# Up and down projections of a decoder layer: from three-part split matmuls to plain fp32 in column groups

### What is the reference?

```python
def causal_dwconv(x, w, b):                      # CONV_W = 3
    T = x.shape[1]
    xp = jnp.pad(x, ((0, 0), (CONV_W - 1, 0), (0, 0)))
    return sum(w[j] * xp[:, j:j + T] for j in range(CONV_W)) + b

def conv_ffn(h, w_up, conv_w, conv_b, w_down):   # w_up 1024 x 5632, w_down 2816 x 1024
    u = causal_dwconv(h @ w_up, conv_w, conv_b)
    g, val = jnp.split(u, 2, axis=-1)
    return (jax.nn.gelu(g, approximate=True) * val) @ w_down
...
        x = x + gate * rmsnorm(y, mix_post_g[l])
        shift, scale, gate = adaln(c, ffn_mod_w[l], ffn_mod_b[l])
        h = rmsnorm(x, ffn_pre_g[l]) * (1.0 + scale) + shift
        y = conv_ffn(h, ffn_w_up[l], ffn_conv_w[l], ffn_conv_b[l], ffn_w_down[l])
        x = x + gate * rmsnorm(y, ffn_post_g[l])
```

### What does the change do?

Up and down use their panels as they are, in plain fp32, and nothing of them is split: `top` and `low_part` of 33 panels, the split of `h2` and of the features go.

- **Up** is done in six units of two slabs (the last unit is one slab, its two 256-column halves side by side). The 64 own tokens of one slab take the PE columns 0 to 63, those of the other the columns 64 to 127 (`own_bank`). The halo is a block of 32 tokens (`GW`); its products take 32-column groups, one for each of two slabs and two k (`halo_bank`), so the sum over k comes out in two parts. ACT copies both banks out. `turn_step(t)` turns two blocks of 128 channels for both slabs at once and adds the halo's parts up with `halo_sum`. There are 11 steps, two for each unit but the last.
- **Down** puts columns 0 to 511 of y into the rows 0 to 63 of one bank and columns 512 to 1023 into the rows 64 to 127 (`slow`). The last norm works on that form; a small matmul with `twins` adds the two rows of a token.
- **Slots.** The five buffers of high parts become slots 10 to 14 once the last branch or out panel in them is used; with the eight old ones this makes 13 for up and down. The panels of a unit are loaded in the order in which it uses them.
- One broadcast of a gate row is dropped from the branch stage, and another is made in two halves of 64 rows.

The diff, cut to its core:

```diff
+UP_ORDER = [UP + 2 * j + half for u in range(UNITS) for half in range(2) for j in range(2 * u, min(2 * u + 2, 11))]
+LAST_SLOTS = [LATE_SLOTS[(UP - LATE + i) % RING_LATE] for i in range(RING_LATE)]
+for i in range(5):
+    LAST_SLOTS.insert(4 + 2 * i, HIGH_SLOTS + i)
...
-SPLIT = [PAN[name] + i for name, n in PANELS if name in ("u", "k", "v", "gkq", "gv", "branch", "out", "up", "down")
+SPLIT = [PAN[name] + i for name, n in PANELS if name in ("u", "k", "v", "gkq", "gv", "branch", "out")
...
+            elif p >= UP:
+                eng.wait_ge(up_used, 2 * ((p - UP) // 4) + (p - UP) % 2 + 1)
...
+                elif slot(p) >= HIGH_SLOTS:
+                    panel_free(sp, [q for q in SPLIT if high_slot(q) == slot(p) - HIGH_SLOTS][-1])
...
-            for i in range(2):
-                top(PAN["up"] + i)
             sqrt_table(0)
...
+            def up_copy(u):
+                act.wait_ge(up_used, 2 * u + 2)
+                if u >= 2:
+                    act.wait_ge(up_turned, 2 * u - 2)
+                width = BW if u < UNITS - 1 else BW // 2
+                copy(up_own[:, u % 2, 0:width], own_bank(u)[:, 0:width], up_copied)
+                copy(up_halo[:, u % 2, 0:width], halo_bank(u)[:, 0:width], up_copied, vblk[:, NM - NMO + 7:NM - NMO + 8])
...
-                tt_(ff[:, j % 2], gel[j % 2], cb[:, j % 2, 2:4], ALU.mult).then_inc(ff_whole, 1)
-                dve.wait_ge(ff_whole, j + 1)
-                dve.tensor_copy(ff_hi[:, pair], ff[:, j % 2]).then_inc(ff_top, 1)
-                dve.wait_ge(ff_top, j + 1)
-                tt_(ff_lo[:, pair], ff[:, j % 2], ff_hi[:, pair].bitcast(F32), ALU.subtract).then_inc(ff_ready, 1)
...
+            def up_half(u, half):
...
+                for kk in range(0, 4, 2):
+                    for k in (kk, kk + 1):
...
+                        for s in range(2):
+                            mm(own_bank(u)[OWN * s:OWN * s + OWN, 0:width], h2[:, 4 * half + k, P - OWN:P], w[s][:, k],
+                               half == k == 0, half == 1 and k == 3, skip_group_check=True)
+                    for s in range(2):
+                        for k in (kk, kk + 1):
+                            at = GW * (2 * s + k - kk)
+                            mm(halo_bank(u)[at:at + GW, 0:width], h2[:, 4 * half + k, P - OWN - GW:P - OWN], w[s][:, k],
+                               half == kk == 0, half == 1 and kk == 2, up_used if s and k == 3 else None,
+                               skip_group_check=True)
+            def turn_step(t):
...
+                for i, b in enumerate(blocks):
+                    m = slice(P * b, P * b + P)
+                    pe.transpose(turned(t)[:, i, :, 2:2 + OWN], up_own[:, u % 2, m],
+                                 ident.ap().rearrange("p (s t) -> p s t", s=2))
+                    mm(turned(t)[:, i, :, 0:2], up_halo[:, u % 2, m], halo_sum[:, :, :], True, True,
+                       up_turned if i else None, skip_group_check=True)
+            for u in range(UNITS):
+                for half in range(2):
+                    up_half(u, half)
+                    if u:
+                        turn_step(2 * u - 2 + half)
...
             for j in range(NF // 2):
-                panel_split(pe, PAN["down"] + j)
-                pe.wait_ge(ff_ready, j + 1)
+                panel_here(pe, DOWN + j)
+                pe.wait_ge(ff_ready, min(2 * (j // 2) + 2, 11))
                 for kk in range(2):
                     for c in range(2):
+                        mm(slow[OWN * c:OWN * c + OWN, :], ff[:, 2 * j + kk], panel(DOWN + j, D)[:, kk, BW * c:BW * c + BW],
+                           j == kk == 0, j == NF // 2 - 1 and kk == 1, down_used if kk and c else None,
+                           skip_group_check=True)
+                if j == 0:
+                    turn_step(2 * UNITS - 2)
```

More of the change, by code:

```diff
@@ L78 @@
 LATE_SLOTS = (0, 3, 4, 5, 6, 7, 1, 2)
+UP, DOWN = PAN["up"], PAN["down"]
+UNITS = 6
+UP_ORDER = [UP + 2 * j + half for u in range(UNITS) for half in range(2) for j in range(2 * u, min(2 * u + 2, 11))]
+LAST_LOADS = UP_ORDER + list(range(DOWN, PAN["end"]))
 MOD_SLABS = (0, 2, 1, 3)
@@ L116 @@
 LOW_BY_POOL = [p for p in SPLIT if PAN["gkq"] <= p < LATE or
-               p >= LATE and ((p - PAN["branch"]) % 2 if p < PAN["down"] else p - PAN["down"] in (1, 3, 5, 8))]
+               p >= LATE and (p - PAN["branch"]) % 2]
 LOW_BY_DVE = [p for p in SPLIT if p not in LOW_BY_POOL]
@@ L238, in build_program @@
         chunkmask = sb("chunkmask", [P, P])
-        halves = sb("halves", [P, OWN])
+        halo_sum = sb("halo_sum", [P, 2, 2])
         csil = sb("csil", [P, NK])
@@ L881, in _, with squares @@
                 top(PAN["out"] + 2 + i)
-            def squares(part, use, first):
+            def squares(use, first):
                 for i in range(2):
@@ L1376, in inverse_rms @@
                 st.settle()
-            def gated(part, n, row, m, done):
-                dve.wait_ge(y_sq, done)
-                tt_(ytmp[part, m], acc(n)[part, :], rows[part, row, m], ALU.mult).then_inc(acc_out[n % 4], 1)
-            def residual(part, use, first, base, dst, signal):
-                for c in range(2):
-                    m = slice(BW * c, BW * c + BW)
-                    acc_copied(dve, use + c)
-                    stt(dst[part, m], ytmp[part, m], stat[part, first + 4:first + 5], base[part, m], ALU.mult, ALU.add
-                        ).then_inc(signal, 1)
@@ L1390, in _, with gated @@
-            whole, last = slice(0, P), slice(0, OWN)
-            lows(PAN["up"], 1)
-            dve.wait_ge(xown_here, 16)
-            slow_copied(dve, SLOW["gates"] + 3)
-            inverse_rms(whole, 32, 0, (ACC["out"], 0))
-            residual(whole, ACC["out"], 32, xown, x1, x1_ready)
-            inverse_rms(whole, 40, 1)
+            def gated(c):
+                n, m = ACC["out"] + c, slice(BW * c, BW * c + BW)
+                dve.wait_ge(y_sq, c + 1)
+                tt_(ytmp[:, m], acc(n)[:, :], rows[:, 0, m], ALU.mult).then_inc(acc_out[n % 4], 1)
@@ L1397, in _ @@
+            dve.wait_ge(xown_here, 16)
+            slow_copied(dve, SLOW["gates"] + 1)
+            inverse_rms(32, 0, True)
+            for c in range(2):
+                m = slice(BW * c, BW * c + BW)
+                acc_copied(dve, ACC["out"] + c)
+                stt(x1[:, m], ytmp[:, m], stat[:, 36:37], xown[:, m], ALU.mult, ALU.add).then_inc(x1_ready, 1)
+            inverse_rms(40, 1)
             for i in range(2):
@@ new lines, in _ @@
+            for t in range(11 + 1):
+                if t < 11:
+                    conv(t)
+                if t:
+                    gated_product(t - 1)
+            slow_copied(dve, SLOW["gates"] + 2)
+            dve.wait_ge(x1_moved, 32)
+            dve.wait_ge(down_used, NF // 2)
+            dve.wait_ge(y_summed, 1)
+            ts(stat[:, 50:51], turned(0)[:, 0, 0, 0:1], 1.0 / D, EPS, ALU.mult, ALU.add).then_inc(y_var, 1)
+            dve.wait_ge(y_sq, 5)
+            st.do(tt_(y_gated, slow[:, :], rows_2, ALU.mult))
@@ L1935, in _ @@
                 for kk in range(2):
                     for c in range(2):
-                        k, n, m = 2 * j + kk, ACC["down"] + c, slice(BW * c, BW * c + BW)
-                        for wp in (1, 0) if k else (0, 1):
-                            end, read = k == NF - 1 and wp == 0, kk == c == 1 and wp == 0
-                            rws = slice(0, OWN if wp else P)
-                            mm(acc(n)[rws, :], ff_both[:, k, rws], w[wp][:, kk, m], k == 0 and wp == 0, end,
-                               acc_done if end else down_used if read else None, skip_group_check=True)
```

271 lines of the change are left out of this document (136 added, 135 removed), and 1 row of the table ACC.

### Where does the old version spend its time?

The page is one execution under the profiler, slowest core; times in us unless marked ns, Lnnn a source line. Parts: engine busy times, 40 slices in busy tenths (PEclk is TensorE's granted clock), DMA queues, the critical chain, the costliest instruction groups (busy, mean ns, idle before and its releaser), DMA issues.

```text
span 507.4 us, 5643 instructions; the slowest of 8 cores (494.4 to 507.4 us)
## 1 busy us (share of the span) xinstructions
PE 421.9 (83%) x2064; PEld 276.9 (55%) x2064; DVE 318.2 (63%) x615; ACT 235.5 (46%) x294; POOL 201.0 (40%) x131
## 2 busy tenths in 40 slices
PE   0549998939799959999779999999792989999765
PEld 0415676727577528666224545466472867777442
DVE  2699825992699949500220321357977699999992
ACT  5640445202531132713271556667274876667642
POOL 2690099450100044231300000036462899888740
PEclk9967999978989988999897999999886999999878
DMA  8997565690625594243999996454854589999800
GB/s 215 321 333 242 165 167 165 223 243 34 166 85 155 163 275 152 84 165 95 298 315 341 335 310 213 167 207 166 289 221 174 196 305 317 307 314 307 326 0 21
DMA packets 16635, 108.79 MB, mean 214 GB/s; under 512 B 2112, under 2 KB 2256, under 8 KB 4320
## 3 DMA queue, kind: packets, MB, share of 16 engines
q1 hardware_dynamic: 14560, 103.03, 61.6%
q0 software_dynamic: 1536, 4.48, 3.4%
q10 hardware_dynamic: 512, 0.94, 0.8%
HBM read 106.60 MB, written 1.57 MB: 213 GB/s over the span
## 4 chain that ended last, share of the span: by engine, by line
PE 48%; DVE 31%; DMA 11%; issue 4%; ACT 4%; SPq 1%; DVEq 0%; ACTq 0%
PE bank L1462 45%; DVE ring_r L467 7%; DMA h_lo<-panels 5%; DMA ring<-panels 4%; DVE r_s L1429 3%; PE bank L1577 2%; DVE r_s L1423 2%; DVE h_hi_r L467 2%; DVE h_lo_r L467 2%; DMA cols_sb<-cols 1%; ACT highs_r L609 1%; DVE h_lo_r L1084 1%; DVE r_tmp L959 1%; DVE r_tmp L956 1%; DVE r_tmp L957 1%
## 5 line engine op out<-in xcount | busy, mean ns | idle before, releaser
L467 POOL TENSOR_TENSOR ring_r<-ring,highs_r 128x2048 fp32r<-128x2048 f32 x9 | 48.1, 5345 | 99.1 <-ACT highs_r L609 99.1
L609 ACT ACTIVATE highs_r<-ring 128x2048 fp32r<-128x2048 f32 x20 | 38.2, 1909 | 26.7 <-DMA ring<-panels 14.8
L1462 PE MATMUL bank<-h_hi_r,highs_r 128*128 128x512 f32 x80 | 35.4, 442 | 13.3 <-DVE ring_r L467 8.3
L1462 PE MATMUL bank<-ring,r_s 128*128 128x512 f32 x80 | 39.5, 647 | 6.2 <-DMA ring<-panels 5.7
L1577 PE MATMUL bank<-ident,r 128*128 128x128 f32 x88 | 14.8, 317 | 23.7 <-DVE r L1010 16.2
L1462 PE MATMUL bank<-h_lo_r,highs_r 128*128 128x512 f32 x80 | 33.8, 422 | 0.0
L1462 PE MATMUL bank<-h_hi_r,ring_r 128*128 128x512 f32 x80 | 33.7, 422 | 0.0
L1462 PE MATMUL bank<-highs_r,r_u_r 128*128 128x512 f32 x80 | 27.8, 415 | 5.5 <-DVE ring_r L467 2.7
L1462 PEld LDWEIGHTS bank<-ring,r_s 128*128 128x128 f32 x80 | 15.8, 204 | 29.1 <-issue 20.4
L467 DVE TENSOR_TENSOR ring_r<-ring,highs_r 128x2048 fp32r<-128x2048 f32 x11 | 29.6, 2701 | 0.3
L1304 DVE CUSTOM_DVE_ANT_0 r_tmp<-bank,mb 128x512 f32<-128x512 f32 x8 | 5.5, 690 | 38.0 <-PE bank L1462 38.0
(11 more groups left out here) (406 smaller groups left out, 1105.3 us busy)
## 6 DMA issues: line engine op xcount, KB each, us to landing
ring<-panels SPq DMA_DIRECT2D x65, 1024.0 KB, 7.6
h_hi<-panels SPq DMA_DIRECT2D x15, 1024.0 KB, 7.2
h_lo<-panels SPq DMA_DIRECT2D x14, 1024.0 KB, 7.7
r<-x SPq DMA_DIRECT2D x4, 512.0 KB, 9.5
r<-panels SPq DMA_DIRECT2D x2, 1024.0 KB, 13.0
u_dram<-r_u POOLq DMA_DIRECT2D x1, 1024.0 KB, 6.9
r_u<-u_dram POOLq DMA_DIRECT2D x8, 128.0 KB, 4.1
r_s<-rows POOLq DMA_DIRECT2D x1, 512.0 KB, 4.4
```

The source lines that it names most:

```text
L467: eng.tensor_tensor(low_at(p), panel_at(p), high_at(p).bitcast(F32), ALU.subtract).then_inc(signal, 1)
L609: act.activation(dst, src, ACT.Copy, scale=scale).then_inc(signal, 1)
L1462: ins = pe.matmul(dst, w, moving, start=start, stop=stop, **kw)
```

### How fast was the old version?

| | us |
|---|---|
| median of 3 runs | 521.69 (507.01 to 533.08) |
| profiled execution, its own time | 509.15 |
| its span on the slowest core, core 6 | 507.4 (the eight cores 494.4 to 507.4) |
| PE, DVE, ACT and POOL busy | 421.9, 318.2, 235.5, 201.0 |
| share of the chain that ended last | PE 48%, DVE 31%, DMA 11% |

### Faster or slower?

The edit saved 3.3% of the run time.

| | before | changed |
|---|---|---|
| median, us | 514.35 (505.47 to 533.08, 4 runs) | 488.27 (487.74 to 490.28, 4 runs) |
| profiled execution | 509.15 | 490.28 |
| its span | 507.4 | 488.5 (the eight cores 477.1 to 488.5) |

The changed kernel takes 0.967 of the time [0.964, 0.970], 3.3% less. Executions in which two or four cores ran a long stretch at a lower granted clock are left out of every ratio, and a kernel that had few others gets none.

What follows compares the result with a forecast made beforehand. DVE was taken to set up's pace, with PE and DMA close behind. Up's start, low clock, up, turn steps and down summed to 479.8 us; tail 3.05, end 3.3 and 1.75 outside gave 488.0, range 478 to 504.

Steps and rivals of the forecast that it cites:

- Ahead of up: Before up: DVE's short addition no longer held by POOL (1.7 us) and h2 unsplit (2.0 us), so up starts at 388.1.
- Groups side by side: PE in up and down: column groups, including two of 64 columns, run in parallel, 0.86 us a round.
- Changes of form: PE in up: switching column-group width costs 0.10 us each, four per half unit, 0.4 us of its 5.56.
- Turn step: PE in up: two transposes and two small sums, 0.75 us each, 11 steps, 8.3 us.
- Clock: PE at up's start: the lower granted clock after idle time still costs about 2.5 us.
- Down: PE in down: 44 matmuls of 64 columns in two groups take 19.3 us.
- Tail: After down's last matmul: 3.05 us to the store's issue instead of 4.7, then 3.3 us as before.
- DMA: Loads in up and down: at 314 GB/s they end at 467 us, 11 us before PE needs the last panel.
- PE pauses, and the clock falls: Rival in up and down: PE waits, dearer changes of form and lower-clock stretches give 496 to 500 us; chance 20%.
- in a row: Rival in up and down: 64-column matmuls run one after another, 546 us; bad or no group overlap had 7%.
- DMA at the end: Rival in down: with a faster PE, the last panel's load sets the end, about 477 us; chance 8%.
- covered DVE time: Rival in up: the next bound is met at once, so up gains nothing, about 504 us; chance 3%.

Runs made afterwards that it cites:

- pool_twice: Changed kernel with two more unused 128x2048 subtractions on POOL after its last low part; 488.07 to 518.62 us, no ratio.
- full_width: Changed kernel with up in plain fp32 but without column groups, one full-width matmul per slab and k; 501.78 us, 0.991 of before.
- down_in_a_row: Changed kernel with both halves of each down panel on PE columns 0 to 63, so they cannot overlap; 505.69 us, 0.999 of before.
- long_bursts: Changed kernel with all own matmuls of a half unit first, then all halo ones, two changes of form fewer; 482.91 us, 0.954 of before.
- after_again: The changed kernel unchanged, run on another chip for a second trace; 485.27 us in its one execution.

### Why was the prediction right, and where a step missed?

The forecast of 488.0 us met the median of 488.27, and the reasons held where most of the sum lies. That it was met to 0.3 us is in part luck: the changes of form were priced 2.1 us too low and the turn steps 1.0 too high, and the clock's loss differs from one execution to the next. The terms are taken in turn, against the profiled execution, which took 490.28.

- *Ahead of up.* 388.1 forecast, 387.9 measured. Both parts are there: the addition back to 0.16 us, and no split of `h2`. pool_twice shows the first part's mechanism.
- *Groups side by side.* Right: 0.86 us for a round of two 64-column groups and of four 32-column groups alike; full_width and down_in_a_row show what they are worth, 13.5 and 17.4 us. The Trainium skill (TensorE: Matmul & The Clock Gate, "Measured speedup vs the span model") has 3.07 times for four tiles that share the rows of the array; here the groups share its columns, and four matmuls in a round of 0.86 us, for 0.87 each at full width, gain four times within a burst.
- *Changes of form.* **Missed in size:** four changes at 0.10 each ("So 0.10") were to come to 0.4 in a half unit and came to 0.57, because the way back from 32 to 64 columns costs 0.16. A half unit is 5.73 us and not 5.56: 1.7 us over ten, 0.4 over the last unit. long_bursts confirms it (0.29 for two). The rows at hand already had the dearer way back: in the earlier trace rows eight matmuls of 32 columns take 1.86 us where two rounds are 1.72, so 0.14 lie in the return to 128 columns, which the prediction counted as part of the burst and then left out of its 0.86. The 0.175 us for a drain in the Trainium skill's TensorE: Matmul & The Clock Gate, "Single matmul latency", lay above both.
- *Turn step.* 0.66 us against 0.75: 1.0 us less over 11.
- *Clock.* **Missed:** 2.5 us for the low clock were forecast. The profiled run lost 4.1: 3.3 over the first three half units (20.47 against 3 x 5.73) and 0.8 in the next. About 2 us of it are the 1.2 GHz of up's start (after_again: 19.18 against 17.2), the other 2 the stretch at 0.81, which no row of before had. The Trainium skill, TensorE: Matmul & The Clock Gate, Part 1, has a peak-current limiter at 13/16 once three cores of a die run dense matmuls, held while the load lasts. The level agrees; the trace differs in the rest, for it lasted 15.2 us on core 6 and 4.7 on core 0 in a load of about 95 us.
- *Down.* 19.4 against 19.3.
- *Last matmul.* 1.7 + 0.4 + 1.6 + 0.1 − 1.0 − 0.2 = 2.6 us later than forecast by these terms; 482.25 against 479.8, 2.45.
- *Tail.* 2.93 against 3.05 up to the store, then 3.3 as said.
- *DMA.* **Missed:** the last panel has landed at 464 and not at 467, since the loads run at 338 to 348 GB/s from 400 to 440 us and not at the 314 of the earlier trace rows; the margin is 16 us and not 11. What was said of the slots, "end some 12 us later, at the edge", came out: the last issue is 10 us later (464.74 against 454.45), 2 us of margin are left, and it cost nothing.
- *Where the gain lies.* 15.9 us were forecast from up and down together, 13.2 came. The sum had no split between the two; the traces put 1.0 in up and 12.2 in down.
- *Size against before.* The sum gave 4% against a profiled run of 509.15, which lay 0.6% above the mean of the two runs near it (505.47 and 507.01); the ratio is 3.3%.
- *Signs.* PE is busy all the time from 390 to 480 us and down never waits for DMA, as said. PEclk is 0.96 and not 1.00, and DVE is busy for 36% and not 45%.

The rivals: in a row (546 us), DMA at the end (477) and covered DVE time (504) did not come; *PE pauses, and the clock falls* came in part, as dearer changes and a clock stretch, without a pause of PE.

The time left in the stretch is PE's alone. The kernel with long bursts is 5 us faster than the changed one, of which the traces show 3.5: it beats both kernels.

### What carries over to other kernels?

Where a split format keeps DVE, ACT and POOL at work for PE, price plain fp32 with the array filled by column groups: a round of groups cost the same 0.86 us with two of 64 columns or four of 32, and in up that decided between a gain of 3.3% and one of 0.9%. Look also where the engine that does the splitting keeps PE waiting: down's matmuls take the 19.4 us that they took before, and its 12.2 us are waits, and the low clock behind them, that are gone. Count the changes of group width, and put like bursts together. Before giving memory to more load slots, look whether the engine that uses them ever waits: here a stop of the loads of some 8 us was free, with 2 us of margin left.

### What was not expected of the hardware?

- A stretch at granted clock 0.81 came on all eight cores shortly after up's start, when PE ran without a pause: 4.7 us on cores 0 and 1, 8.3 on 2 and 3, 15.2 on 4 to 7 in the changed kernel. It was absent in another execution of it, and where fillers kept the clock up it came just the same. In these traces it goes with the chip more than with the kernel: on one chip all three profiled kernels have it there, and six kernels on three other chips do not.
- Going from 32 to 64 columns costs 0.16 us, from 64 to 32 only 0.12, where the earlier trace rows had 0.10 for a change from 128 to 32.
- POOL's wide subtraction holds a DVE addition of one column for 2.25 us, until it ends; this had been read from the earlier trace rows and is now reproduced.
- The loads ran at 348 GB/s from 400 to 420 us, where the full stretch of the earlier trace rows had 314.
